# Silu and high parts behind the next slot's split, routing tables moved into the last expert, and a reordered end

## The edit

- ScalarE: each `silu` and `hT_high` stands one split later; the two halves of `evacuate_x` stand together ahead of split 41. VectorE: each `hT_low` stands one split later, and `evacuate_x` likewise.
- The part of `route` that makes what only the last expert and its successors need (`from_row`, the gates, the overflow tables, `steer`) becomes `spill_table`, which VectorE runs in the last expert behind `hT_low(0)`. `route` gets one copy (`loads`). The tables move from `hmul` to `gain0`, and the load of the final gain waits until `spill_table` is done.
- The end: three of the four additions of earlier experts' rows stand ahead of the low parts of y and the fourth behind them; TensorE gets 8 small matmuls ahead of the scatter; the squares of the final norm write to `back` and start when three of the four residual additions are done.

```diff
-            for m in range(2, len(gains)):
+            for m in range(2, 4):
                 pool.wait_ge(hn_ready, 4 * (m - 2) + 4)
                 load_gain(m)
...
+            pool.wait_ge(steer_ready, 2)
+            load_gain(4)
...
# ScalarE, item
-                splits(3, 6)
+                splits(3, 7)
                 act.wait_ge(rows_written, 16 * 2 * NT)
                 silu(0)
-                splits(6, 12)
+                splits(7, 13)
                 hT_high(0)
-                splits(12, 14)
+                splits(13, 15)
                 silu(1)
-                splits(14, 24)
+                splits(15, 25)
                 hT_high(1)
-                splits(24, 26)
+                splits(25, 27)
                 silu(2)
-                splits(26, 35)
+                splits(27, 36)
                 hT_high(2)
-                splits(35, 36)
+                splits(36, 37)
                 silu(3)
-                splits(36, 40)
+                splits(37, 41)
                 hT_high(3)
-                splits(40, 41)
                 if ahead:
-                    evacuate_x(it + 1, halves=[0])
+                    evacuate_x(it + 1)
+                    splits(41, 45)
...
             act.activation(stat[:, 3, 0:1], eps_c[:, 0:1], ACT.Sqrt)
-            act.wait_ge(res_added, RES_BASE + 4 + 4 * extra)
-            roots(4, lambda t: None)
+            roots(4, lambda t: act.wait_ge(res_added, RES_BASE + 3 + t + 4 * extra), squares=back)
...
# VectorE: these lines of route become spill_table()
+            def spill_table():
+                first_two = topf[:, :, 0:TOP_K]
+                step(dve.tensor_scalar(pairs(here), first_two, E - 1.5, None, ALU.is_lt))
...
+                dve.tensor_copy(steer[0:1, OVER + 1:OVER + 2], over[0:1, 1, E - 1:E]).then_inc(steer_ready, 1)
...
# VectorE, route
                 dve.tensor_copy(to_row, row_of).then_inc(rows_found, 1)
...
                 dve.wait_ge(ranks_done, 2)
+                step(dve.tensor_copy(loads, pY0[:, 0:E]))
                 evacuate_x(0, halves=[0], src=GATHER_BANK)
...
# VectorE, item
-                splits(10, 12)
+                splits(10, 13)
                 hT_low(0)
                 if not ahead:
                     if spill:
                         dve.wait_ge(pick_turned, turn)
+                    else:
+                        spill_table()
...
-                splits(12, 18)
+                splits(13, 18)
                 gated(1)
-                splits(18, 24)
+                splits(18, 25)
                 hT_low(1)
...
                 if not spill:
                     dve.wait_ge(back_loaded, 16 * 2 * NT)
...
+                    add_back(0, 0)
+                    add_back(0, 1)
+                    dve.wait_ge(back_added, NT)
+                    add_back(1, 0)
                 for d in range(2):
                     cols = slice(d * BANK, (d + 1) * BANK)
                     dve.wait_ge(yhi_ready, d + 1 + 2 * turn)
                     dve.tensor_tensor(y_lo[:, cols], pY[d][:, :], y_hi[:, cols].bitcast(F32),
                                       ALU.subtract).then_inc(ylo_ready, 1)
+                if not spill:
+                    add_back(1, 1)
+                    dve.wait_ge(back_added, 2 * NT)
...
# TensorE, item, ahead of the scatter
+                keep_clock(pS[2], 8)
                 pe.wait_ge(pickT_ready, turn + 1)
```

More of the change, by code:

```diff
@@ L157, in hybrid_encoder @@
         places = np.cumsum([0, NT * E, NT * E, NT * E, NT * E, 2 * NT * E, 2 * E, OVER * E, OVER * TAB * E]).tolist()
-        lg, top, topf, sel, oh, over, ohj, prod = (hmul[:, a:b].rearrange("p (t e) -> p t e", e=E)
+        lg, top, topf, sel, oh, over, ohj, prod = (gain0[:, a:b].rearrange("p (t e) -> p t e", e=E)
                                                    for a, b in zip(places, places[1:]))
-        rt = hmul[:, places[-1]:places[-1] + 4 * NT].rearrange("p (r t) -> p r t", r=4)
+        rt = gain0[:, places[-1]:places[-1] + 4 * NT].rearrange("p (r t) -> p r t", r=4)
         own_at = places[-1] + 4 * NT
-        own = hmul[:, own_at:own_at + 2 * NT * E].rearrange("p (t e) -> p t e", e=E)
-        rank_of, row_of, here, moved = (hmul[:, own_at + 2 * NT * (E + i):own_at + 2 * NT * (E + i + 1)]
+        own = gain0[:, own_at:own_at + 2 * NT * E].rearrange("p (t e) -> p t e", e=E)
+        rank_of, row_of, here, moved = (gain0[:, own_at + 2 * NT * (E + i):own_at + 2 * NT * (E + i + 1)]
                                         for i in range(4))
+        loads = gain0[:, own_at + 2 * NT * (E + 4):own_at + 2 * NT * (E + 4) + E]
         lgT = sg[0:E, 0:SEQ]
-        assert own_at + 2 * NT * (E + 4) <= BANK
         with nc.sbuf_tensor("mixT_hi", [P, KT, SEQ], F32R) as mixT_hi, \
@@ L547, in split_half, with roots @@
                 act.activation(slot_hi(n)[:, 0:KT * P], raw[:, n % RAW, 0:KT * P], ACT.Copy).then_inc(hi_ready, 1)
-            def roots(m, wait):
+            def roots(m, wait, squares=hn):
                 for t in range(NT):
@@ L553, in roots @@
                     wait(t)
-                    act.activation(hn[:, t, :], h[:, t, :], ACT.Square, accum_out=stat[:, 0, k:k + 1]).then_inc(sq_ready, 1)
+                    act.activation(squares[:, t, :], h[:, t, :], ACT.Square, accum_out=stat[:, 0, k:k + 1]).then_inc(sq_ready, 1)
                     act.wait_ge(sq_ready, k + 1)
@@ L727, in item @@
                                    ACT.Copy).then_inc(pickT_ready, 1)
[L728 to L731, removed]
+                    splits(41, 42)
                 for d in range(2):
@@ L947, in dense, with step, pairs @@
                 add_residual(pS, lambda q: finished(q, 1, b + DENSE_SLOTS), 4)
+            steps = [0]
+            def step(*results):
+                for ins in results:
+                    steps[0] += 1
+                    ins.then_inc(route_step, 1)
+                dve.wait_ge(route_step, steps[0])
+            def pairs(v):
+                return v.rearrange("p (t k) -> p t k", t=NT)
+            def spill_table():
+                first_two = topf[:, :, 0:TOP_K]
+                step(dve.tensor_scalar(pairs(here), first_two, E - 1.5, None, ALU.is_lt))
+                step(dve.scalar_tensor_tensor(out=moved, in0=rank_of, scalar=float(P), in1=here, op0=ALU.is_lt,
+                                              op1=ALU.mult))
+                step(dve.scalar_tensor_tensor(out=here, in0=row_of, scalar=-NOWHERE, in1=moved, op0=ALU.add,
+                                              op1=ALU.mult))
+                step(dve.tensor_scalar(moved, here, NOWHERE, None, ALU.add))
+                dve.tensor_copy(from_row, moved).then_inc(rows_found, 1)
+                step(dve.tensor_copy(gate_of[:, :, :], rt[:, 2:4, :]))
+                step(*[dve.tensor_scalar(oh[:, 2 * t, :], oh[:, 2 * t, :], rt[:, 2, t:t + 1], None, ALU.mult)
+                       for t in range(NT)])
+                step(*[dve.scalar_tensor_tensor(out=tab[:, 0:E, GATE + t], in0=oh[:, 2 * t + 1, :],
+                                                scalar=rt[:, 3, t:t + 1], in1=oh[:, 2 * t, :], op0=ALU.mult,
+                                                op1=ALU.add) for t in range(NT)],
+                     dve.tensor_copy(tab[:, 0:E, EID], iota[:, 0:E]))
+                step(dve.tensor_scalar(over[:, 0, :], loads, float(P), None, ALU.is_gt))
+                step(dve.tensor_tensor_scan(over[:, 1, :], one_row[:, :], over[:, 0, :], 0.0, ALU.mult, ALU.add))
+                step(*[dve.scalar_tensor_tensor(out=ohj[:, j, :], in0=over[:, 1, :], scalar=float(j + 1),
+                                                in1=over[:, 0, :], op0=ALU.is_equal, op1=ALU.mult)
+                       for j in range(OVER)])
+                step(*[dve.tensor_tensor(prod[:, j * TAB:(j + 1) * TAB, :],
+                                         tab[:, 0:E, :].rearrange("p e c -> p c e"),
+                                         ohj[:, j:j + 1, :].to_broadcast([P, TAB, E]), ALU.mult)
+                       for j in range(OVER)])
+                step(dve.tensor_reduce(tab[:, E:E + OVER, :].rearrange("p e c -> p (e c)"), prod, AX.X, ALU.add))
+                step(dve.tensor_scalar(tab[:, E:E + OVER, RANK:RANK + NT], tab[:, E:E + OVER, RANK:RANK + NT],
+                                       -float(P), None, ALU.add))
+                dve.tensor_copy(steer[0:1, 0:OVER + 1], tab[0:1, E:E + OVER + 1, EID]).then_inc(steer_ready, 1)
+                dve.tensor_copy(steer[0:1, OVER + 1:OVER + 2], over[0:1, 1, E - 1:E]).then_inc(steer_ready, 1)
@@ L949, in route @@
             def route():
                 norm(3)
[L951 to L958, removed]
                 dve.wait_ge(logits_done, 1)
@@ L987, in route @@
                 last.then_inc(pick_ready, 1)
-                def pairs(v):
-                    return v.rearrange("p (t k) -> p t k", t=NT)
-                first_two = topf[:, :, 0:TOP_K]
```

(34 more changed lines are left out.)

## The computation

```python
def swiglu(h, wg, wu, wd):
    return (jax.nn.silu(h @ wg) * (h @ wu)) @ wd

def moe_swiglu(h, router_w, wg, wu, wd):
    logits = (h @ router_w).astype(jnp.float32)
    top_v, top_i = lax.top_k(logits, TOP_K)                 # 2 of 8 experts
    gates = jax.nn.softmax(top_v, axis=-1)
    combine = jnp.sum(jax.nn.one_hot(top_i, N_EXPERTS) * gates[..., None], axis=-2)
    out = jnp.zeros_like(h)
    for e in range(N_EXPERTS):
        out = out + combine[..., e:e + 1] * swiglu(h, wg[e], wu[e], wd[e])
    return out

def reference(...):                                          # 256 tokens of 1024
    h = x
    for i in range(2):
        h = h + hybrid_mixer(rmsnorm(h, norm_mix_g[i]), ...)
        hn = rmsnorm(h, norm_ffn_g[i])
        h = h + (swiglu(hn, dense...) if i == 0 else moe_swiglu(hn, router..., moe...))
    return rmsnorm(h, norm_final_g)
```

## Where the time went without the edit

| what | value |
|---|---|
| time, median of 3 runs | 1364.11 us (1363.45 to 1364.22) |
| the profiled execution: its own time, span | 1365.69 us, 1363.9 us |
| TensorE busy | 1340.3 us, 98% |
| VectorE, ScalarE busy | 1067.6 us (78%), 894.2 us (66%) |
| high part of a slot (ScalarE, L541), low part (VectorE, L768) | 1.92 us, 2.29 us |
| matmuls of an expert, start to start | 0.23 us; 0.43 us between 392.0 and 394.6 |
| first transposes of the next expert's tokens in the loop, first to last of seven | 499.3 and 1219.2 us |
| DMA share busy in the experts | 0.99 to 1.00, at 375 to 379 GB/s |

### Profiler output for the unedited kernel

The page is one execution under the profiler, slowest core; times in us unless marked ns, Lnnn a source line. Parts: engine busy times, 40 slices in busy tenths (PEclk is TensorE's granted clock), DMA queues, the critical chain, the costliest instruction groups (busy, mean ns, idle before and its releaser), DMA issues.

```text
span 1363.9 us, 18229 instructions
## 1 busy us (share of the span) xinstructions
PE 1340.3 (98%) x6818; PEld 1132.5 (83%) x6818; DVE 1067.6 (78%) x767; ACT 894.2 (66%) x678; POOL 24.5 (2%) x36
## 2 busy tenths in 40 slices
PE   8999999999999999999999999999999999999996
PEld 7989999978878888888888888888888888888885
DVE  5575444455779888888988888898888889888887
ACT  5354333354457777778777777777777777777774
POOL 1100000000010000000000000000000000000020
PEclk9999999999999999999999999999999999999998
DMA  9958777541989999999999999999999999999960
GB/s 334 309 179 267 250 246 251 185 152 68 372 329 374 375 374 380 377 379 345 408 370 371 372 394 373 354 402 377 364 363 402 373 350 403 375 376 385 365 226 33
DMA packets 160279, 442.71 MB, mean 325 GB/s; under 512 B 7520, under 2 KB 52832, under 8 KB 160240
## 3 DMA queue, kind: packets, MB, share of 16 engines
q1 hardware_dynamic: 158224, 435.84, 87.0%
q0 software_dynamic: 2016, 6.34, 1.3%
HBM read 424.85 MB, written 17.30 MB: 324 GB/s over the span
## 4 chain that ended last, share of the span: by engine, by line
PE 92%; DVE 3%; ACT 2%; issue 1%; DMA 1%; DVEq 0%; SPq 0%; ACTq 0%
PE pS L1153 9%; PE pS L1155 9%; PE pS L1154 9%; PE pY L1155 8%; PE pY L1153 8%; PE pY L1154 8%; PE pU L1153 7%; PE pU L1154 6%; PE pU L1155 6%; PE pG L1153 6%; PE pG L1155 6%; PE pG L1154 6%; PE pS L1424 2%; DVE w_lo L768 1%; ACT w_hi L541 1%
## 5 line engine op out<-in xcount | busy, mean ns | idle before, releaser
L768 DVE TENSOR_TENSOR w_lo<-raw,w_hi 128x2048 fp32r<-128x2048 f32 x201 | 457.7, 2290 | 152.0 <-ACT w_hi L541 152.0
L541 ACT ACTIVATE w_hi<-raw 128x2048 fp32r<-128x2048 f32 x201 | 384.4, 1916 | 173.0 <-PE pS L1155 65.7
L768 DVE TENSOR_TENSOR w_lo<-late,w_hi 128x2048 fp32r<-128x2048 f32 x144 | 327.2, 2290 | 51.7 <-ACT w_hi L541 51.6
L541 ACT ACTIVATE w_hi<-late 128x2048 fp32r<-128x2048 f32 x144 | 274.7, 1920 | 68.7 <-PE pY L1155 40.7
L1153 PE MATMUL pS<-w_hi,xT_hi 128*128 128x512 f32 x444 | 173.4, 391 | 0.0
L1155 PE MATMUL pS<-w_hi,xT_lo 128*128 128x512 f32 x444 | 173.3, 390 | 0.0
L1154 PE MATMUL pS<-w_lo,xT_hi 128*128 128x512 f32 x444 | 173.1, 390 | 0.0
L1153 PE MATMUL pY<-w_hi,hT_hi 128*128 128x512 f32 x384 | 150.2, 391 | 0.0
L1155 PE MATMUL pY<-w_hi,hT_lo 128*128 128x512 f32 x384 | 149.6, 389 | 0.0
L1154 PE MATMUL pY<-w_lo,hT_hi 128*128 128x512 f32 x384 | 149.4, 389 | 0.0
L768 DVE TENSOR_TENSOR w_lo<-late_mix,w_hi 128x2048 fp32r<-128x2048 f32 x48 | 109.9, 2290 | 23.4 <-ACT w_hi L541 23.4
(11 more groups left out here) (275 smaller groups left out, 2083.5 us busy)
## 6 DMA issues: line engine op xcount, KB each, us to landing
raw<-in_moe_w_gate_dram SPq DMA_DIRECT2D x64, 1024.0 KB, 7.6
late<-in_moe_w_up_dram SPq DMA_DIRECT2D x64, 1024.0 KB, 7.5
raw<-in_moe_w_down_dram SPq DMA_DIRECT2D x56, 1024.0 KB, 7.7
late<-in_moe_w_gate_dram SPq DMA_DIRECT2D x40, 1024.0 KB, 7.3
late<-in_moe_w_down_dram SPq DMA_DIRECT2D x40, 1024.0 KB, 7.2
raw<-in_moe_w_up_dram SPq DMA_DIRECT2D x24, 1024.0 KB, 7.8
late_mix<-in_moe_w_up_dram SPq DMA_DIRECT2D x24, 1024.0 KB, 6.6
raw<-in_w_in_dram SPq DMA_DIRECT2D x16, 1024.0 KB, 6.9
```

The source lines that it names most:

```text
L541: act.activation(slot_hi(n), slot_raw(n), ACT.Copy).then_inc(hi_ready, 1)
L768: dve.tensor_tensor(slot_lo(n), slot_raw(n), slot_hi(n).bitcast(F32), ALU.subtract).then_inc(lo_ready, 1)
```

## On the chip

The edit hardly moved the run time (-0.34%).

The changed kernel took 1359.72 us (median of 8 runs, 1358.54 to 1359.90), the kernel before 1363.98 us in the same runs (8 runs, 1363.01 to 1365.64): a ratio of 0.9966, 95% interval 0.9955 to 0.9977, so 4.3 us less. The profiled executions differ by more (1365.69 and 1359.75 us of time, spans 1363.9 and 1357.8 us), because the one of before is 1.7 us above its kernel's median; the experiments show where it ran at a lower clock.

A forecast was written before the change was run, and what follows sets the result against it. TensorE was taken to bound the experts. The terms summed as 1364.1 - 5.8 - 3.5 + 5.0 - 0.8 = 1359.0 us; the stated prediction was 1359.2 us, 8 in 10 between 1355.8 and 1362.2 us.

The forecast's parts named there:

- Silu behind the split, 5.8 us less: Experts: with the split ahead of the Silus, 0.24 us goes at three Silu groups in each of eight experts, 5.8 us less.
- High parts of h and x bring nothing: Experts: the high parts of h and x show no such loss in ScalarE's starts, so moving them gives nothing.
- Tables out of the routing, 3.5 us less: First expert's start: at most 1.9 us of TensorE wait goes, plus some 1.6 us if slow matmuls regain full pace.
- Tables in the last expert, 5 us more: Last expert: slot 13's low part comes about 3.8 us too late; with a slow clock behind that gap, 5 us more.
- The end, 0.8 us less: End: TensorE's 1.96 us wait shrinks by 1.3 us, but the fourth addition delays the residuals; 0.8 us less.
- The step on the early squares: Final norm: VectorE's own issue sets the reciprocal, 2.54 us after the residuals, so early squares give nothing.
- the slow clock behind the two short waits: Slow matmuls behind the first expert's wait, 0.43 instead of 0.23 us apart: some 1.6 us; no separate clock term for the end.
- The case on the other side: Last expert's tables stall costs 7 us with its clock and Silu spacing stays, VectorE-bound: 1366.5 us; slower given 0.03.

## Review

### Why the prediction was right, and where its terms were off

Forecast were 1359.2 us (1355.8 to 1362.2) from 1364.1 us, by a sum of terms that gives 1359.0 us; measured were 1359.72 us, 4.3 us less. The main cause is the order of Silu and split on ScalarE: with that alone changed, the kernel took 1358.46 us, 5.7 us less than before.

- **Silu behind the split, 5.8 us less.** Held. ScalarE's starts behind a Silu pair were 2.96 us apart before and are 2.72 us apart now; six experts took 719.9 us and now take 715.4 us, 0.75 us each, for 0.72 us forecast. It works because a split must begin the moment TensorE frees a buffer, while Silu's result is wanted only several slots later.
- **High parts of h and x bring nothing.** Held: with the silus alone moved, the six experts took the same 715.4 us.
- **Tables out of the routing, 3.5 us less.** The wait of 1.9 us went, as forecast. The 1.6 us of slow clock behind it is not in every execution: with the routing as before, another execution waited 1.92 us there and kept the clock at 1.00. Against that execution the stretch from the routing to the second expert is 2.0 us shorter, against the slow one 4.4 us, and 0.7 us of the latter is Silu's. With the tables back in the routing the slow clock came with the wait, and the stretch was 3.8 us longer than in the changed kernel.
- **Tables in the last expert, 5 us more.** Held, and it is the largest loss: TensorE waits 3.54 us, then runs at the lower clock for 3.4 us. With the tables taken back into the routing the last expert took 127.6 instead of 133.1 us, 5.5 us less, and the kernel 1357.64 us. With small matmuls in the gap the clock stayed up and the stretch was 1.6 us shorter. The argument was that VectorE runs only 1.2 us ahead of TensorE, since three split buffers allow no more, whatever its mean load says: it was busy 101 to 102 us of the 117 us windows of the experts before. The argument held, but its figures were off in two places that partly cancel. The lead was 1.9 us (1252.99 to 1254.93 us), because TensorE had turned a hidden piece in between, eight small matmuls that put the next product off by 0.8 us (1248.57 to 1249.36 us). And the forecast's own terms, 1.3 + 4.15 + 0.9 + 2.3 us of work against a lead of 1.2 us and one slot of 2.72 us, make 4.7 us too late and not the 3.8 us that it states. With what was measured, 8.4 us of work (1252.99 to 1261.35 us) less 1.9 and 2.72 us, 3.7 us come out. That 3.8 us lay so close is luck.
- **The end, 0.8 us less.** The size was off both ways, because the baseline was one execution with a slow clock. Between the two profiled executions the end is 2.0 us shorter. But from the first high part of y to the reciprocal, an execution with the old end at full clock took 8.7 us, the profiled one of before 10.3 us, and the new end 8.3 us in four executions. So the new end at full clock is 0.4 us shorter: 0.2 us up to the first residual addition (4.09 and 3.91 us from the first high part of y), and 0.2 us between the last addition and the reciprocal (1.87 and 1.63 us), a gap that differs between executions of one code too. The other 1.6 us were slow clock and a late issue. TensorE was ready for the low part of y 0.65 us before it came (1344.54 and 1345.19 us) instead of 1.96 us, the 1.3 us less that were forecast. The eight small matmuls put ahead of the scatter then held the first product back until 1346.24 us, but that cost nothing: the residual additions waited for VectorE's fourth addition of earlier experts' rows, which ended at 1347.26 us, 0.3 us behind the first product, as the prediction had feared, and the first of them started at 1347.29 us. The step on the early squares held: with the squares late again the reciprocal came 1.63 us behind the last addition, as with them early. Its figure of 2.54 us was one execution's; others show 1.63 and 1.87 us.

The stretches of the two traces add up to -4.4 - 4.5 + 4.9 - 2.0 = -6.0 us, the difference of the two spans (6.1 us), where the medians give 4.3 us. The profiled execution of before had two stretches of slow clock, at the first expert and at the end, and took 1365.69 us, 1.7 us over the median; both stretches stayed at full clock in another execution with the same waits, which had a longer slow stretch near its start instead (0.60 against 0.79 between 10 and 18 us). With the lengths of that one the sum is -5.7 (Silu alone, by the medians) - 2.0 + 5.5 - 0.4 = -2.6 us. The median lies between the two, as it would if the slow clock comes in some executions. It came at the first expert in two of the three profiled executions with that wait and at the end in one of the two with the old end. The runs without a trace here fit: of eleven of the kernel before, those of 1362.70 to 1363.14 us had a mean granted clock of 0.996 or 0.997, those of 1364.17 to 1364.61 us one of 0.995 or 0.996. Where in them the clock fell is not known. The step of the prediction that failed is thus the slow clock behind the two short waits, taken as it stood in one trace. It belonged into the range rather than into the sum, and a sum that came within 0.7 us of the median is in part luck, as these stretches differ by more than that from one execution to the next. (The case on the other side was given as 1366.5 us; its terms, 1364.1 - 3.5 + 7 - 0.8, make 1366.8 us.)

The forecast of "faster" came true although one of the change's three parts works against it: its move of the tables costs 5.5 us and buys 3.8 us in the traces.

### What to carry to other kernels

Read an engine's lead over its consumer from the buffers, not from its mean load: an engine that idles 13% of a stage can still be only 1 to 2 us ahead, and then 4.8 us of other work between two refills stall the consumer for 3.5 us. Among several tasks of an in-order engine, the one that refills a scarce buffer goes first and the one with a far deadline second; that one swap was worth more than the rest of the change together. Before work is moved out of a prologue, compare the wait it ends there (here 1.9 us) with the one it opens in the new place (3.5 us).

### What the runs showed of the hardware

- The same wait does not always bring the same clock. TensorE had run at 1.00 up to each of these waits, and the clock was still 0.98 to 1.00 in them. Behind 1.9 to 2.1 us without a matmul at the first expert, the granted clock was 0.94 and then 0.50 for 3.0 us in one execution, 0.50 from the first matmul on in another, and 1.00 throughout in a third; behind 1.96 us at the end it was 0.53 in one and 1.00 in another. Behind 3.5 us it was 0.50 after 0.9 us at 0.99. Near the start, behind waits of 1.5 to 1.6 and 0.9 to 1.2 us with eight small matmuls between them, the same code ran at full clock in two executions and at 0.50 for a time in four, and reached the routing 1.0 to 2.4 us later in those. A clock term behind a wait of 2 us should be carried as a chance and not as a sure cost. The Trainium skill, "TensorE: Matmul & The Clock Gate", section "What's actually happening", describes a gate that lets through a part of the 2.4 GHz pulses by how busy the engine has lately been, with 1.2 GHz as its lower level; the 0.50 and the spacings of 0.43 and 0.23 us agree with these two levels.
- Small matmuls that compute nothing can hold the clock. Thirteen of them (26 passes, 3.06 us) in the gap of the last expert kept it at 1.00, where it fell to 0.50 without them, and made the slot behind the gap 1.6 us shorter. They also hold up what stands behind them: eight of them took 1.95 us ahead of the scatter in the changed kernel (1344.54 to 1346.49 us), although the low part of y that the scatter needs was ready at 1345.19 us, and the first product came 1.0 us after it. The clock was full behind them, but no run leaves them out, so what they bring there is not shown.
